# Dense matmuls between the attention's products, in pieces of eight in place of four

**Profiler page.** One profiled execution on the slowest core, in us unless ns is written; L12 is line 12 of the kernel. 1 busy time (PEld: TensorE's weight loads), 2 busy tenths in 40 slices (PEclk: granted clock), 3 DMA queues, 4 the chain that ended last, 5 costly groups with the idle time before them and its releaser, 6 DMA issues.

```text
span 2151.7 us, 34675 instructions; the slowest of 8 cores (2140.1 to 2151.7 us)
## 1 busy us (share of the span) xinstructions
PE 2047.8 (95%) x13360; PEld 1210.2 (56%) x13510; DVE 725.1 (34%) x1396; ACT 599.8 (28%) x1053; POOL 143.1 (7%) x273
## 2 busy tenths in 40 slices
PE   3999999999999889999999899999999999999999
PEld 2885444334444444854478644444688644444888
DVE  2431123778888862026632511110111111101111
ACT  3444553778776632230000500000000000000000
POOL 0000001000000000000000000000000000000000
PEclk8999999999999999999999999999999999999999
DMA  8452139552343355835995244444334544443554
GB/s 218 141 113 45 32 69 167 110 96 67 84 94 94 94 127 138 203 61 116 249 232 119 53 73 73 73 76 79 69 69 76 94 73 75 77 79 66 113 121 114
DMA packets 80528, 221.72 MB, mean 103 GB/s; under 512 B 15408, under 2 KB 18096, under 8 KB 78064
## 3 DMA queue, kind: packets, MB, share of 16 engines
q0 software_dynamic: 38736, 137.34, 37.1%
q1 hardware_dynamic: 41632, 82.16, 11.6%
HBM read 328.20 MB, written 29.88 MB: 166 GB/s over the span
## 4 chain that ended last, share of the span: by engine, by line
PE 75%; DVE 11%; issue 4%; DMA 4%; ACT 4%; DVEq 0%; POOL 0%; ACTq 0%; SPq 0%; POOLq 0%
PE ps L1116 57%; PE ps L1127 14%; DVE arena L1506 5%; ACT arena L1266 2%; DMA arena<-w_in 2%; DVE arena L1402 1%; DVE arena L1542 1%; PE ps L1175 1%; DVE arena L1509 1%; DMA arena<-escr 1%; ACT arena L1306 1%; DMA arena<-w_out 1%; PE ps L1148 1%; DVE arena L1546 1%; DVE arena L1508 1%
## 5 line engine op out<-in xcount | busy, mean ns | idle before, releaser
L1116 PE MATMUL ps<-arena 128*128 128x512 bf16 (+2 forms) x8106 | 1557.5, 348 | 14.2 <-DMA arena<-w_out 2.1
L1116 PEld LDWEIGHTS ps<-arena 128*128 128x128 bf16 (+1 forms) x8256 | 800.4, 99 | 683.2 <-issue 35.0
L1127 PE MATMUL ps<-arena 128*128 128x256 bf16 x2816 | 307.7, 273 | 2.0 <-DVE arena L1626 2.0
L1127 PEld LDWEIGHTS ps<-arena 128*128 128x128 bf16 x2816 | 275.4, 98 | 34.8 <-issue 3.0
L1379 ACT ACTIVATE arena<-ps 128x512 f32<-128x512 f32 x88 | 52.5, 597 | 690.7 <-PE ps L1116 690.7
L1626 DVE TENSOR_TENSOR arena<-ps,arena 128x512 bf16<-128x512 f32 x88 | 60.8, 691 | 540.5 <-PE ps L1116 540.5
L1506 DVE TENSOR_SCALAR_CACHE_REDUCE arena<-arena 128x2048 bf16<-128x2048 f32 (+6 forms) x112 | 172.6, 1541 | 5.4 <-DVE arena L1509 0.3
L1306 ACT ACTIVATE arena<-ps,arena 128x512 bf16<-128x512 f32 (+1 forms) x266 | 156.6, 658 | 37.4 <-PE ps L1175 36.3
L1633 DVE TENSOR_TENSOR arena<-arena,ps 128x256 f32<-128x256 f32 x128 | 53.9, 421 | 255.2 <-PE ps L1127 255.2
L1266 ACT ACTIVATE arena<-arena 128x2048 bf16<-128x2048 f32 x24 | 45.7, 1906 | 240.0 <-DVE arena L1620 221.9
L1326 ACT ACTIVATE arena<-ps,arena 128x512 bf16<-128x512 f32 (+1 forms) x160 | 95.0, 657 | 41.3 <-PE ps L1206 41.1
(11 more groups left out here) (105 smaller groups left out, 835.8 us busy)
## 6 DMA issues: line engine op xcount, KB each, us to landing
arena<-w_in POOLq DMA_DIRECT2D x96, 512.0 KB, 8.9
arena<-w_gate POOLq DMA_DIRECT2D x44, 512.0 KB, 6.8
arena<-w_up POOLq DMA_DIRECT2D x44, 512.0 KB, 6.2
arena<-x_perm SPq DMA_DIRECT2D x16, 1024.0 KB, 7.2
gscr<-arena SPq DMA_DIRECT2D x64, 256.0 KB, 3.6
arena<-gscr SPq DMA_DIRECT2D x64, 256.0 KB, 7.4
arena<-w_down POOLq DMA_DIRECT2D x32, 512.0 KB, 7.0
arena<-x_perm SPq DMA_DIRECT2D x32, 256.0 KB, 15.6
```

Source lines behind the costliest of these rows:

```text
L1116: ins = e.matmul(out, lhs(c), rhs(c), start=(c == 0), stop=(c == u.mms - 1))
L1127: ins = e.matmul(psb[tt][:, 0:256], aT[:, f0 + c, tt * 128:(tt + 1) * 128], slot[:, c, 0:256], start=(f0 + c == 0), stop=(f0 + c == 21))
```

**Starting point.**

- time, median of 3: 2156.89 us (2154.19 to 2158.86)
- profiled execution, its own time: 2153.31 us
- its span on the slowest core: 2151.7 us
- PE busy: 2047.8 us (95%)
- DVE busy: 725.1 us (34%)
- ACT busy: 599.8 us (28%)
- L1116, dense matmuls of the whole kernel: 1557.5 us, x8106

**Task.**

```python
h = _rmsnorm(x, norm1_g[l])
proj = h @ w_in[l]                     # (4, 2048, D_IN)
q, k, v, q_i, k_i, w_i, u_b, v_b, g_a, g_b = _split_cols(proj)
...
# per block of 128 queries: indexer, top 256 keys, masked attention over 8 heads of 128
head_scores = jax.nn.relu(jnp.einsum('bqhd,bsd->bqhs', qib, k_idx_f))
score = jnp.einsum('bqhs,bqh->bqs', head_scores, wib) * idx_scale
_, sel = lax.top_k(score, n_sel)
...
p = jax.nn.softmax(logits, axis=-1).astype(v.dtype)
...
merged = (jax.nn.sigmoid(g_a) * (out_a @ w_proj_a[l])
          + jax.nn.sigmoid(g_b) * (out_b @ w_proj_b[l]))
x = x + merged @ w_out[l]
h = _rmsnorm(x, norm2_g[l])
x = x + (jax.nn.silu(h @ w_ffn_gate[l]) * (h @ w_ffn_up[l])) @ w_ffn_down[l]
```

**Modification.** The three kinds of units that are used as filler in the attention stage are cut into two pieces of eight matmuls instead of four pieces of four. The matmuls, their operands and their order among themselves stay.

```diff
 def fm(d, kind, p, blk, **kw):
+
     d.unit(kind, p, blk, 16, 1.0, **kw)
...
     for b in range(4):
         for cc in range(2):
-            fm(d, 'qi', (b, cc, 0), bl['qi0'][b])
+            fm(d, 'qi', (b, cc, 0), bl['qi0'][b], step=8)
     d.mark('qi0')
     for b in range(4):
         for cc in range(2):
-            fm(d, 'q', (b, cc, 0), bl['q0'][b])
+            fm(d, 'q', (b, cc, 0), bl['q0'][b], step=8)
     d.mark('q0')
...
     for (g, c2, blk) in bl['gate']:
         for cc in range(2):
             for n in range(2):
-                fm(d, 'gate', (g, 2 * c2 + cc, n), blk, after=store)
+                fm(d, 'gate', (g, 2 * c2 + cc, n), blk, after=store, step=8)
```

**Outcome.** Change in run time: +1.8%.

The change makes the kernel slower: the ratio to the kernel before is 1.0177, with a 95% interval of 1.0150 to 1.0203, or 38 us. The two undisturbed executions of the changed kernel took 2194.53 and 2196.65 us, and all comparisons here leave disturbed executions out.

A forecast was written before the change was run, and what follows sets the result against it. The prediction took TensorE to set the end, VectorE close behind. Shorter waits for masked weights gave 6 us and the longer attention cost nothing: 2156.9 - 6 = 2151 us, range 2134 to 2170 us.

The forecast's parts named there:

- TensorE sets the end and VectorE follows closely behind: Attention stage: in three 25 us windows TensorE is busy 23.3, 22.9, 19.2 us, VectorE 21.8, 22.1, 17.3 us.
- A lengthening of the attention under the 40 us of dense work left over costs nothing: Attention stage: a lengthening under 40 us is filled with dense matmuls that had to run anyway, at no cost.
- A product of the attention that becomes ready during a piece is passed 0.44 us later on average: TensorE in the attention: pieces grow from 0.89 to 1.78 us, delaying products ready during one by about 0.44 us.
- the sum: Whole kernel: 2156.9 - 6 = 2151 us, with only the shorter mask waits counted and the attention's lengthening free.
- the risk that I wrote down: Attention: about a hundred delays of 0.44 us use the 44 us reserve; 10 us more idle, 2167 us; slower 0.30.
- the 180 matmuls counted there: After the attention: 180 dense matmuls of 512 columns, 40.0 us, taken as the reserve that fills its lengthening.
- The 27 waits for masked weights: TensorE's second attention product waiting for VectorE: each wait shorter by up to 0.44 us, up to 12, half taken.

**Why the prediction was wrong.**

**The main cause.** With pieces of eight the attention stage takes 72 us longer on core 0 (its last product at 891.2 in place of 819.2 us). The dense matmuls that stood behind it, 37 us, cover about half of that; for the rest TensorE has too little to run, and the core's span grows by 34.4 us. TensorE's idle time in the stage grows from 29 to 69 us by the trace, and 28 of the 69 us lie in its last 63 us. Putting 192 more dense matmuls into the list shows it: the kernel with fours paid 45 us for them, the kernel with eights only 17 us, since 104 of them ran inside the stage, which on seven of the eight cores ended no later for it. Most of the 72 us come from the order: the same eights run in an order planned with fours gave a stage of 459.1 us in place of 513.2 us.

**TensorE sets the end and VectorE follows closely behind.** This held for the kernel before (idle for 29 and 82 of 440 us of the stage on core 0), and the change turned it around for the last 60 us. In the changed kernel TensorE is busy for 35.3 of the 63 us from 829 to 892 us on core 0, and its granted clock there falls to 0.76 of full speed on average, so part of the time to the lower level (1.2 of 2.4 GHz), with waits of up to 9.0 us in that stretch.

**A lengthening of the attention under the 40 us of dense work left over costs nothing.** This mechanism was right where the list is laid out with the larger pieces. With eights in the q and qi units alone the stage grew by 26 us and the time by 5.8 us (ratio 1.0027, 1.0003 to 1.0050). With eights run in the order planned with fours it did not hold: the stage grew by 17.5 us and the kernel by 13 us, since the 176 matmuls behind the stage had fixed places.

**A product of the attention that becomes ready during a piece is passed 0.44 us later on average; the attention's lengthening stays under the 40 us in reserve, and the sum puts it at nothing.** This step failed, in its size and in its reason. The size: 72 us, not under 40, so a term put at 0 cost 34.4 us on core 0. Even the risk that I wrote down, a hundred places with half the growth of a piece, came to 44 us. The reserve was also a little smaller than 40 us: 8 of the 180 matmuls counted there stand ahead of the last product, and 172 behind it. It could have been read before any run: the list that the program lays out has 172 dense matmuls behind the attention with fours and none with eights. The length could not, since the planner's own clock for TensorE at the end of the attention grows by only 19 us (483.8 to 503.2). The reason has two parts.

First, the delay is not an average of half a piece. In the first scores the plan puts one piece into nearly every gap, with fours and with eights. The timeline of TensorE on core 0, before:

```profile
384.25 0.40 PE L1187 MATMUL ps<-arena 128*32 128x512 bf16 x4
384.58 0.61 PE L1175 MATMUL ps<-arena 64*128 64x512 bf16 x4
385.12 1.04 PE L1116 MATMUL ps<-arena 128*128 128x512 bf16 x4
386.08 0.40 PE L1187 MATMUL ps<-arena 128*32 128x512 bf16 x4
```

and after:

```profile
385.85 0.40 PE L1188 MATMUL ps<-arena 128*32 128x512 bf16 x4
386.18 0.61 PE L1176 MATMUL ps<-arena 64*128 64x512 bf16 x4
386.72 1.90 PE L1117 MATMUL ps<-arena 128*128 128x512 bf16 x8
388.55 0.40 PE L1188 MATMUL ps<-arena 128*32 128x512 bf16 x4
```

From one sum (L1187, L1188) to the next it took 1.83 us and now takes 2.70 us: the full growth of the piece, 0.87 us, each time. Even here the length of the piece is only part of it. With half the columns in the order of eights the way from one sum to the next still takes 2.46 us, though the piece is as short as a four was (the sum is L1191 in that kernel, and L1488 are VectorE's relus):

```profile
382.54 0.40 PE L1191 MATMUL ps<-arena 128*32 128x512 bf16 x4 [0.48 <-DVE arena L1488]
382.87 0.61 PE L1179 MATMUL ps<-arena 64*128 64x512 bf16 x4
383.41 1.05 PE L1120 MATMUL ps<-arena 128*128 128x256 bf16 x8
385.00 0.40 PE L1191 MATMUL ps<-arena 128*32 128x512 bf16 x4 [0.55 <-DVE arena L1488]
```

In the list laid out with fours, one more score product mostly stands between a sum and the scores that it needs; with eights mostly only the piece does, and in this run the sum waits about 0.5 us for the relus. So 0.63 of the 0.87 us stay without a longer piece.

Second, and larger, the piece is a step of the clock with which the whole order is planned, so other lists changed too. This order includes how many dense matmuls stand in each gap. Two pairs of runs separate the order from the length of a piece. With TensorE running eights in both, the order planned with fours needs 459.1 us for the stage and the order planned with eights 513.2 us: 54 us. With the dense matmuls cut to half their columns in both (the other half of their results left out), the two orders need 443.2 and 491.7 us: 48.5 us, at granted clocks below 1. So some 50 of the 72 us on core 0 are the order, and some 20 us the time for which a piece holds TensorE (459.1 against 441.6 us, and 513.2 against 491.7 us).

Where the order loses is seen on VectorE, whose busy time in the stage hardly changes (358 us of 380 to 820 us before, 367 us of 380 to 892 us after) while its idle time grows from 82 to 145 us. Its waits on core 0, before (380 to 820 us):

```profile
DVE arena L1542 <- ACT arena L1326: 9.9, 22, 1.8
DVE arena L1484 <- PE ps L1175: 7.2, 13, 0.9
DVE arena L1446 <- ACT arena L1287: 6.7, 7, 1.6
...
DVE arena L1530 <- DMA arena<-escr: 3.2, 1, 3.2
```

and after (380 to 892 us):

```profile
DVE arena L1485 <- PE ps L1176: 28.2, 20, 2.3
DVE arena L1543 <- ACT arena L1327: 23.3, 25, 3.6
DVE arena L1531 <- DMA arena<-escr: 19.9, 5, 8.8
DVE arena L1447 <- ACT arena L1288: 13.4, 8, 3.1
```

It waits longer for scores (L1485), for exponentials (L1543), for the bias tables of the next row tile (L1531) and for the norms of q (L1447): 84.8 in place of 27.0 us, about as much as its idle time grew. With half the columns in the order of eights it still waits 18.0, 24.1 and 19.2 us for the first three, though the products no longer stand behind longer pieces; with half the columns in the order of fours it waits 4.4, 9.2 and 9.8 us. With eights run in the order of fours it waits 13.2, 16.6 and 4.8 us, so the longer piece has a part in the first two. The order shows how the 19.9 us arise. The step on L1531 (L1530 before) waits for a load that may start only when VectorE has made the last masked weights of the row tile before. At the five tiles where it waits, VectorE's list has 2, 2, 5, 2 and 1 steps between those weights and this step; with fours it has 6, 5, 10, 5 and 1, and only the last one waits. The planner reckons 3.0 us for that load; from issue to landing it took 4.9 us before and 5.7 us after (medians, 480 to 892 us). The Trainium skill, PSUM — Partial Sum Buffer, Engine vs sequencer instructions, says that the queues of ScalarE and VectorE are strict FIFO; the waits above agree, since no later work of the list fills them, not even the longest of 8.8 us. Which of these waits the others follow from was not tried.

**The 27 waits for masked weights get shorter by up to 12 us, of which the sum took 6.** They got longer, on core 0 from 19.2 us in 30 waits to 41.4 us in 40: VectorE makes the weights later, as it waits longer itself.

**Not in the prediction at all:** the product with ones of each q unit now comes right behind the unit and waits for ScalarE's square, 6.7 us in 8 waits, which no dense work fills.

**What to carry to other kernels.**

Before a filler is made coarser, compare the gaps that it fills with its length: a gap shorter than a piece is given a whole piece, so the stage can stretch by the full growth of the piece at every gap, and the stretch is free only while filler is left over. How much is left over changes with the piece, and the list that was laid out shows it (here 172 matmuls became none). Where an order is planned from estimated clocks, the piece is also the planner's time step, and the lists of the other engines change with it; two kernels with the same order and different pieces, and two with different orders and the same pieces, separate the two. Deferred steps that are counted in dense work need a look as well, since a larger piece can bring them forward to the place that they were deferred from.

**What was not expected of the hardware.**

With the dense matmuls cut to half their columns, TensorE's granted clock fell to a mean of 0.89 (order of eights) and 0.95 (order of fours) over 380 to 925 us of core 0, where all columns gave 0.97 and 1.00. TensorE was busy for 405 and 426 of these 545 us, and for 477 and 516 us with all columns, so in these runs the filler that kept TensorE busy also kept the clock up for the attention's small products. The attention gained nothing from the time set free, at that lower clock (443.2 against 441.6 us in the order of fours).
